# Two attentions: the reciprocal of the softmax sum moved from a scaling of rows into the product that turns the probabilities

### Which function is being tuned?

```python
# ab: MLA (8 heads) and GQA (8 heads, 2 key heads)
def ctx_attention(q, k, v, sink=None):            # context queries see the 256 context keys
    s = einsum('bqkgd,bnkd->bkgqn', qg, k) * d ** -0.5
    p = softmax(s, axis=-1)
    o = einsum('bkgqn,bnkd->bqkgd', p, v)
def joint_dense_attention(q, k, v, kc, vc):       # latent queries see 256 + 256 keys
    sc = einsum('bqkgd,bnkd->bkgqn', qi, concat(kc, k)) * d ** -0.5
    return einsum('bkgqn,bnkd->bqkgd', softmax(sc), concat(vc, v))
# cd: latent queries only, context keys, a window of local keys, and a sink in the sum
p = softmax(concat([s_ctx, s_loc, s_snk], axis=-1), axis=-1)
```

### What does the change do?

VectorE no longer scales the row of probabilities. It multiplies the identity by the reciprocals of the sums, which makes a 128x128 diagonal matrix, into one of four places among constants that are spent by then. TensorE replaces each transpose by an ordinary matmul with the unscaled probabilities as the stationary operand and the diagonal as the moving one, so that a block comes out turned and scaled at once. The order of the work, the waits, the banks and the copies stay.

```diff
+        inverse = [con[:, at:at + P] for at in [cols["before"][0]] + [cols["levels"][0] + 512 + P * i for i in range(3)]]
...
                         for i in range(hi - lo):
-                            mm = pe.transpose(ps[:, i * P:(i + 1) * P], prob[u % 4][:, i * P:(i + 1) * P], ident)
+                            mm = pe.matmul(ps[:, i * P:(i + 1) * P], prob[u % 4][:, i * P:(i + 1) * P], inverse[u % 4],
+                                           start=True, stop=True)
...
                         link(dve.reciprocal(rden, den))
-                        p = prob[u % 4][:, 0:(hi - lo) * P]
-                        dve.tensor_scalar(p, p, rden, None, ALU.mult).then_inc(p_scaled, 1)
+                        dve.tensor_scalar(inverse[u % 4], ident, rden, None, ALU.mult).then_inc(p_scaled, 1)
```

### What did one profiled run look like?

The page is one execution under the profiler, slowest core; times in us unless marked ns, Lnnn a source line. Parts: engine busy times, 40 slices in busy tenths (PEclk is TensorE's granted clock), DMA queues, the critical chain, the costliest instruction groups (busy, mean ns, idle before and its releaser), DMA issues.

```text
span 1064.5 us, 11944 instructions
## 1 busy us (share of the span) xinstructions
PE 960.1 (90%) x4352; PEld 513.7 (48%) x4353; DVE 368.5 (35%) x874; ACT 291.8 (27%) x678; POOL 27.8 (3%) x48
## 2 busy tenths in 40 slices
PE   2999989999958887778769999999999999999998
PEld 1464446455434332223223665557444544677763
DVE  1200497614451000000000313186776523345442
ACT  3210543222411000000001222267666511225330
POOL 0100200000000000000001000000000000000000
PEclk9999999999989998999899999999999999999999
DMA  9964474585299999999999302104445012442421
GB/s 352 335 235 160 79 263 158 182 301 188 96 395 339 400 394 398 394 339 394 397 396 352 128 1 79 70 1 158 165 153 146 14 40 82 156 159 79 116 44 39
DMA packets 99372, 217.69 MB, mean 205 GB/s; under 512 B 2852, under 2 KB 5208, under 8 KB 99176
## 3 DMA queue, kind: packets, MB, share of 16 engines
q1 hardware_dynamic: 94480, 206.45, 54.0%
q0 software_dynamic: 1696, 5.72, 2.1%
q10 hardware_dynamic: 3128, 4.62, 1.2%
HBM read 211.27 MB, written 5.51 MB: 204 GB/s over the span
## 4 chain that ended last, share of the span: by engine, by line
PE 77%; DMA 9%; DVE 5%; ACT 3%; issue 2%; SPq 2%; POOLq 1%; ACTq 0%; POOL 0%; DVEq 0%
PE bank L578 27%; PE bank L805 9%; PE bank L592 9%; DMA arena<-in_w_up_e_dram 4%; PE bank L875 4%; PE bank L818 3%; PE bank L960 3%; PE bank L979 3%; PE bank L544 3%; PE bank L870 3%; PE bank L970 3%; DMA arena<-in_w_gate_e_dram 2%; DMA arena<-in_w_mod_dram 2%; SPq L1133 2%; PE bank L786 2%
## 5 line engine op out<-in xcount | busy, mean ns | idle before, releaser
L578 PE MATMUL bank<-arena 128*128 128x512 f32 (+3 forms) x768 | 307.6, 558 | 1.9 <-ACT arena L1336 0.7
L578 PEld LDWEIGHTS bank<-arena 128*128 128x128 f32 x768 | 144.4, 191 | 152.0 <-issue 140.8
L805 PE MATMUL bank<-arena 128*64 128x512 f32 x512 | 122.0, 631 | 22.6 <-issue 20.3
L592 PE MATMUL bank<-arena 128*128 128x256 f32 (+1 forms) x384 | 99.3, 417 | 1.5 <-ACT arena L1569 1.5
L805 PEld LDWEIGHTS bank<-arena 128*64 128x64 f32 x512 | 43.8, 145 | 98.9 <-issue 96.1
L592 PEld LDWEIGHTS bank<-arena 128*128 128x128 f32 x384 | 72.0, 190 | 29.5 <-issue 21.7
L818 PE MATMUL bank<-arena,con 128*64 128x512 f32 x272 | 62.1, 597 | 9.6 <-ACT con L1409 9.0
L1407 ACT ACTIVATE con<-bank 128x256 f32<-128x256 f32 x16 | 6.1, 383 | 191.3 <-PE bank L805 191.3
L544 PE MATMUL bank<-arena,silu_c 128*32 128x512 f32 x384 | 48.7, 631 | 6.1 <-DMA arena<-in_w_mod_dram 3.5
L2014 DVE TENSOR_TENSOR con<-con,bank 128x256 f32<-128x256 f32 x16 | 6.7, 421 | 131.1 <-ACT con L1407 131.1
L960 PE MATMUL bank<-arena 64*128 64x512 f32 (+3 forms) x160 | 47.1, 540 | 2.2 <-ACT arena L1569 2.2
(11 more groups left out here) (327 smaller groups left out, 960.2 us busy)
## 6 DMA issues: line engine op xcount, KB each, us to landing
arena<-in_w_up_e_dram SPq DMA_DIRECT2D x16, 2048.0 KB, 19.2
arena<-in_w_gate_e_dram SPq DMA_DIRECT2D x16, 2048.0 KB, 19.8
arena<-in_w_down_e_dram SPq DMA_DIRECT2D x16, 2048.0 KB, 19.9
arena<-in_w_mod_dram SPq DMA_DIRECT2D x12, 2048.0 KB, 12.1
arena<-in_mod_w_dram SPq DMA_DIRECT2D x12, 2048.0 KB, 8.3
arena<-in_gla_w_in_dram SPq DMA_DIRECT2D x6, 2048.0 KB, 11.6
arena<-in_cd_w_in_dram SPq DMA_DIRECT2D x6, 2048.0 KB, 7.9
arena<-in_ab_w_in_dram SPq DMA_DIRECT2D x5, 2048.0 KB, 8.1
```

The source lines that it names most:

```text
L578: mm = pe.matmul(ps[:, 0:n], lhs[:, k, tile * P:(tile + 1) * P], w[:, k, c0:c0 + n], start=(k == 0), stop=(k == kd_ - 1))
L592: mm = pe.matmul(ps[:, i * n:(i + 1) * n], w[:, k, c * P:(c + 1) * P], rhs[:, k, 0:n], start=(k == 0), stop=(k == KC - 1))
L805: mm = pe.matmul(up_b[64 * j:64 * j + 64, :], h[:, k, :], blocks[:, g + n:u + n + 1:u - g, :], start=(k == 0), stop=(k == KC - 1), tile_po ...
```

### How long did it take before?

| | |
|---|---|
| median of 3 runs | 1067.27 us |
| the profiled execution | 1066.23 us, span 1064.5 us |
| TensorE matmul busy | 960.1 us (90%) |
| TensorE weight load busy | 513.7 us (48%) |
| VectorE busy | 368.5 us (35%) |
| ScalarE busy | 291.8 us (27%) |
| TensorE transposes of the probabilities (L970) | 256, 37.8 us busy |
| VectorE scalings of the probabilities (L2179) | 80, 34.6 us busy |

### What did the forecast say?

TensorE was taken to set the pace in the attention stretches: 1067.3 us, plus 28.8 for the products, less 4.5 from its idle time, gave 1091.6 us. It predicted 1091 us, 8 times in 10 between 1085 and 1096.5 us.

### What happened to the run time?

New time over old: 1.0222, so slower.

The changed kernel takes 1092.63 us (median of 4 runs, 1088.62 to 1095.64) where the kernel before takes 1067.28 us (median of 4, 1067.17 to 1068.54): 2.2% slower, ratio 1.0222 with a 95% interval of 1.0198 to 1.0247 (the ratios here and below are estimated over all runs and are not the quotients of two medians). The profiled execution after took 1095.64 us, span 1093.9 us.

A forecast was written before the change was run, and what follows sets the result against it.

The forecast's parts named there:

- the price of the new product: Each of 256 turned blocks: a float32 product at 0.223 us against a 0.110 us transpose, 0.113 us more, 28.8 us in all.
- its four stretches: Attention: context queries of "ab", two halves of its latent queries, and "cd"; 64 blocks and 7.2 us added in each.
- TensorE as the limit: In the four attention stretches TensorE sets the pace, idle for only 3.5, 0.05, 1.8 and 3.3 us.
- The rival: Attention pair's latency through VectorE sets the pace; all 11.7 us saved arrives, 1055.6 us; chance of over 0.2% faster 0.03.
- The 4.5 us given back: Over the attention stretches, 4.5 us of the added 28.8 us comes back where TensorE waits.
- half of the idle time: TensorE's 8.7 us idle over the attention stretches bounds what comes back; half of it was taken, 4.5 us.
- Where it came back: The 4.5 us was placed mostly in the context stretch, the second latent half and "cd", the second attention.
- The second weight load hides: In each new TensorE product the second load adds nothing beyond 0.223 us, as L703's measured time already holds it.
- VectorE's saving: VectorE's attention operation shrinks to about 287 ns at 128 columns, saving 11.7 us in all, nearly none on the path.

### Why the prediction came out, and which of its steps did not

The main cause: a transpose is one float32 record for TensorE, the product that replaced it is two, each with a weight load of its own, and TensorE sets the pace of both attentions. The kernel before with its transposes alone turned into products with the identity took 1090.46 us (1.0209 of the kernel before), as much as the whole change (1.0205 and 1.0222 in two sets of runs). With each product cut to a quarter, 64 columns loaded and 64 streamed, it took 1.0028 of it.

- **Direction and total held.** The forecast was 1091 us within 1085 to 1096.5, and 1092.63 us was measured. It took the price of the new product from one of the same shape elsewhere in the kernel: 0.223 us, against 0.110 us for a transpose, times 256 blocks, 28.8 us. The turns after take 1.78 us for eight blocks where they took 0.88, 0.112 us more a block. The forecast gave 64 blocks to each of its four stretches; with its borders the trace before has 56, 56, 72 and 64, and 8 behind the first attention. The total of 256 stands.
- **TensorE as the limit held.** Before, TensorE was idle for 0.05 of 35.9 us in the first part of the latent queries, and from a gate product in that part to the projections behind the attention the time grew from 64.88 to 76.31 us. The convolution and gate projections between the turns of the second attention do not take the work up: from the projections behind the first attention to the last ones behind the second, 179.78 became 186.47 us, 6.7 us longer of at most 7.2. The rival, that VectorE sets the pace and its saving arrives whole, at 1055.6 us, did not come about.
- **The 4.5 us given back were the right size, but half of the idle time was a guess, and the sources were only in part those named.** That the half fits is in part luck. In a second trace of the changed kernel, at full clock, the time from the load of ScalarE's table ahead of the first attention to the last projections behind the second was 24.4 us longer than before in place of 28.8, 4.4 us less. Two sources were offered: VectorE's shorter operation, and added work that fills TensorE's waits. With VectorE scaling the rows as before, and only the products added, the same time grew by 24.8 us, so about 0.4 us are VectorE's, by one trace of each. TensorE's idle time over the attentions fell from 9.4 to 6.9 us, so about 2.5 us are waits filled. The rest is in TensorE's busy time, which grew by 27.0 and not by 28.8 us; why is not shown.
- **Where it came back was partly forecast.** The context stretch, the second latent half and the second attention were named. At 0.1125 us for each block turned there (56 in the context stretch, 64 in each of the others), less what each stretch grew by (4.5, 6.6, 5.8 and 6.7 us in the second trace), 1.8 us came back in the context stretch, 0.6 and 1.4 in the two latent ones and only 0.5 in the second attention, where TensorE had idled for 3.3 us and still idles for 2.85. A wait that was filled, at the end of the first attention before (chain; the turn stands behind VectorE's maximum, a modulation sum and the scaling):

```profile
837.62 0.68 DVE small L2159
...
838.43 0.17 DVE mod L1725
...
838.71 0.50 DVE arena L2179
...
839.25 1.25 PE bank L970 x8
```

  In the changed kernel the same place holds TensorE without a gap:

```profile
857.16 1.06 PE bank L961 x4
858.22 0.59 PE bank L533 x4
858.81 3.57 PE bank L971 x32
862.38 1.88 PE bank L981 x16
```

- **"The second weight load hides" held, with nothing to spare.** With half the weights loaded and all columns streamed the kernel took 1.0221 of the kernel before, as much as with all weights, so the loads added nothing to the streams. But a load is not the lesser of the two: with half the columns streamed and all weights loaded the kernel took 1.0222. Each is long enough to hold the time by itself, and only cutting both brought the records from 0.112 to 0.068 us and the kernel to 1.0028.
- **VectorE's saving was sized right and worth next to nothing here.** The operation took 287 ns, as the slope from 353 ns at 256 columns to 486 ns at 512 had it. Made alone, with the transposes kept, it left the time at 0.9986 (0.9964 to 1.0007). In that kernel's trace the two stretches at full clock, from the gate product to the last projections, were together 1.0 us shorter than before, of 11.7 us of work saved on VectorE in all.

The Trainium skill, "TensorE: Matmul & The Clock Gate", section "Back-to-back issue gap", says that in a stream of weight loads and matmuls the spacing is set by both. The traces agree. In the first part of the latent queries a record of the changed kernel took 0.112 us, 0.108 with half the stream, 0.119 with half the loads and 0.067 to 0.068 with half of both; in the second part these were 0.124, 0.121, 0.119 and 0.067 to 0.068.

### What carries over to other kernels?

Before an exact transpose in float32 is replaced by a product that also scales, price it in records: here the transpose was one record of 0.110 us and the product two, 0.223 us, and on an engine that was busy almost without a gap 24.4 of the 28.8 us of difference arrived. Work saved on VectorE did not pay here, as TensorE seldom waited for it; look at TensorE's idle time in that very stretch, not at VectorE's share. To make this 128x128 product cheaper, both its weights and its streamed columns had to shrink, since either alone held its time.

### What was not expected?

- Loading 128 columns of float32 weights sets nearly the same pace as streaming 128 columns: 0.108 us a record with the stream halved, against 0.112 unhalved, in the first part of the latent queries. The Trainium skill, "TensorE: Matmul & The Clock Gate", section "LDWEIGHTS (loading the stationary operand)", makes the load's time go by the number of its columns, P / 1.2 ns; an estimate from that page is 107 ns for 128 columns, and the traces agree with 0.108 us, while a load's own duration in them is 192 ns.
- The clock at the start of the first attention fell in some executions and not in others, whichever kernel ran. With TensorE busy for 0.26 us between 744 and 746 us, the changed kernel was granted 0.64 and 0.50 in the next two stretches of 2 us, 0.50 being the 1.2 GHz level and 1.00 that of 2.4; its eight records there took 1.71 us in place of 0.89. In the kernel before TensorE was busy for 0.17 us between 740 and 742 us, and the clock stayed at 1.00. The kernel with VectorE's diagonal made but the transposes kept also fell (first row, 1.18 us busy of 3.00; second row, clock 0.66):

```profile
742.00:745.00 3.00, 1.18 (x6) 0.93 (x7) 0.42 (x1) 2.22 (x8) 0.00 (x0) 1.00 1.05 387
745.00:750.00 5.00, 5.00 (x23) 3.62 (x22) 3.12 (x12) 3.36 (x12) 0.00 (x0) 0.66 0.27 99
```

  With half the columns streamed TensorE was busy for 1.30 us in the same window of 3.00 us and the clock stayed at 1.00. The changed kernel's two traces price the low clock at 1.6 us: from the table load ahead of the first attention to the gate product in its latent half they took 63.12 and 61.48 us. Why it falls in one execution and not in another stays open.
- The table load ahead of the first attention begins between 730.73 and 736.32 us over the eight traces, without order by kernel: 5.6 us of scatter that the change does not bring. Times between fixed points of the chain told the kernels apart better than totals: in the changed kernel's two traces the two stretches behind the low clock repeated within 0.01 us.
